# Seven block products in place of eight in the second halves of two feed-forwards, and the modulation sums spread eight, four and four

### What is the reference?

```python
def swiglu(h, w_gu, w_down):
    g, u = jnp.split(h @ w_gu, 2, axis=-1)
    return (jax.nn.silu(g) * u) @ w_down

for layer in range(DEPTH_2):
    last = layer == DEPTH_2 - 1
    mx = jnp.split(jax.nn.silu(c) @ ada_w[layer] + ada_b[layer], N_MOD, axis=-1)
    mc = jnp.split((jax.nn.silu(c_ctx) @ ada_w[layer] + ada_b[layer])[None, :], N_MOD, axis=-1)
    x = x + 0.5 * mx[2][:, None] * swiglu(modulate(rms_norm(x), mx[0], mx[1]), ffn1_w_gu[layer], ffn1_w_down[layer])
    ctx = ctx + 0.5 * mc[2][:, None] * swiglu(modulate(rms_norm(ctx), mc[0], mc[1]), ffn1_w_gu[layer], ffn1_w_down[layer])
    ...
    x = x + 0.5 * mx[8][:, None] * swiglu(modulate(rms_norm(x), mx[6], mx[7]), ffn2_w_gu[layer], ffn2_w_down[layer])
    if not last:
        ...
        ctx = ctx + 0.5 * mc[8][:, None] * swiglu(modulate(rms_norm(ctx), mc[6], mc[7]), ffn2_w_gu[layer], ffn2_w_down[layer])
```

### What does the change do?

In the second half of the second and third feed-forward, the product of gate and up weights with the tokens is cut into a 2x2 by 2x2 block product (gate and up, by two halves of the 1024 features; two halves of the features by two halves of the tokens) and made by Winograd's form of Strassen's scheme: seven block products, of 12 matmuls each and 256 tokens wide, in place of eight, and one more matmul that marks its place in PSUM as written. For every chunk VectorE makes three sums of weight quarters and a changed quarter in place, and all are split again into high and low parts. Partial sums in PSUM are copied by ScalarE where two results share one. The combined activations are made once for each of the two feed-forwards (`blend`), beside the down chunks of its first half, in storage that the modulation sums use at other times. So no modulation sums lie beside the seven products; the groups are eight, four and four in place of six, five and five. One of the four weight slots and one of the three high-part slots serve the sums while the seven products run. Semaphores are shared, and some tables lie at other addresses.

The diff, cut to its core (slot tables, addresses, semaphore aliases and some helpers are left out):

```diff
@@ -27,18 +27,23 @@
 N_MOD = 9
 MOD_W = D
 MOD_PLAN = [(0, m) for m in range(2, N_MOD)] + [(1, m) for m in range(N_MOD)]
-PLAN_FROM = (0, 6, 11, 16)
-SIX_SUMS_AT = {(0, 5): 0, (0, 9): 1, (1, 0): 2, (1, 3): 3, (1, 7): 4, (1, FT_HALF + 1): 5}
-FIVE_SUMS_AT = {(0, 5): 0, (0, 9): 1, (1, 0): 2, (1, 5): 3, (1, 9): 4}
-SUMS_AT = (SIX_SUMS_AT, FIVE_SUMS_AT, FIVE_SUMS_AT)
-TURN_AT = [{(h, j + 1): g for (h, j), g in at.items()} for at in SUMS_AT]
-FIVE_UNITS = {(h, j): [KT * 3 * h + 2 * (j - 1), KT * 3 * h + 2 * j - 1] for h in range(2) for j in range(1, KT + 1)}
-FIVE_UNITS.update({(0, FT_HALF + i): [2 * KT + i] for i in range(KT)})
-SIX_UNITS = {(0, j): [2 * (j - 1), 2 * j - 1] for j in range(1, FT_HALF)}
-SIX_UNITS.update({(0, FT_HALF + i): [20 + i] for i in range(4)})
-SIX_UNITS.update({(1, j): [26 + 2 * j, 27 + 2 * j] for j in range(1, FT_HALF)})
-SIX_UNITS[1, 0] = [24, 25, 26, 27]
-UNITS_AT = (SIX_UNITS, FIVE_UNITS, FIVE_UNITS)
+PLAN_FROM = (0, 8, 12, 16)
+EIGHT_TURNS = {(0, 6): 0, (0, 10): 1, (0, FT_HALF + 6): 2, (1, 1): 3, (1, 5): 4, (1, 8): 5, (1, FT_HALF + 2): 6}
+LAST_TURN = {(0, 2): -1}
+FOUR_TURNS = {**LAST_TURN, (0, 6): 0, (0, 10): 1, (0, FT_HALF + 6): 2}
+TURN_AT = (EIGHT_TURNS, FOUR_TURNS, FOUR_TURNS, LAST_TURN)
+def in_turn(counts):
+    units = iter(range(sum(n for half in counts for n in half)))
+    return {(h, j): [next(units) for _ in range(n)] for h, half in enumerate(counts) for j, n in enumerate(half) if n}
+EIGHT_UNITS = in_turn(([0] + [2] * 10 + [1, 1, 2, 1, 2, 1, 2, 1, 2], [2, 2, 2, 3, 2, 2, 2, 3, 2, 2, 2] + [0, 1, 1, 2, 1, 2]))
+FOUR_UNITS = in_turn(([0] + [2] * 10 + [1, 1, 2], [0] * FT_HALF + [0, 1, 2, 2, 2, 1]))
+UNITS_AT = (EIGHT_UNITS, FOUR_UNITS, FOUR_UNITS, {})
 MODT = N_MOD * KT
 ADA_W = 512
 ADA_GROUPS = [ADA_W]
...
+SEVEN = (1, 2)
+FFN_LENGTH = 2 * len(FFN_CHUNKS)
+MIXER_CHUNKS = 9
+FFN_AT = (FIRST_CHUNKS, FIRST_CHUNKS + FFN_LENGTH + MIXER_CHUNKS, FIRST_CHUNKS + 2 * FFN_LENGTH + MIXER_CHUNKS)
+QUARTER = CHUNK // 4
+SUMS, PAIRS, BLENDS, COPIES = 3, 6, 4, 4
...
+        def corner(x, kh, half):
+            return x[:, 4 * kh:4 * kh + 4, :].rearrange("p k (v h n) -> p k v h n", v=2, h=2)[:, :, :, half, :]
+        def blended(x):
+            return x[:, :, :].rearrange("p k (v n) -> p k v n", v=2)
+        def quarter(x, i):
+            return x[:, QUARTER * i:QUARTER * (i + 1)]
...
+            def last_weights(f, n):
+                pool.wait_ge(E["alone_done"], 1 + 2 * FT_HALF * (SEVEN.index(f) + 1))
+                mod_weights(n - 8, n - 4)
+                after_ffn(2, {0: (n - 4, n - 3), 1: (n - 3, n - 1), 2: (n - 1, n)})
...
+            if 1 in SEVEN:
+                mod_weights(units[1] + 2, units[2] - 8)
+                last_weights(1, units[2])
+            else:
+                mod_weights(units[1] + 2, units[2])
+                after_ffn(2)
+            mod_weights(units[2], units[3] - 8)
+            last_weights(2, units[3])
+            pool_tables(units[3])
             even_squares(1)
...
+            def blend(f, step):
+                (h5, l5), (h4, l4), (h7, l7) = ([blended(x) for x in pair_] for pair_ in BLEND_F)
+                low5, low4, low7 = (blended(pair_[1]) for pair_ in BLEND)
+                made5, made4, made7 = (blended(pair_[0][:].bitcast(F32)) for pair_ in BLEND)
+                high, low_ = hH[:].bitcast(F32), hL[:].bitcast(F32)
+                b12_low = corner(HF32[1], 0, 1)
+                if step == 0:
+                    ve.wait_ge(E["mod_summed"], PLAN_FROM[f] + BLENDS - 1)
+                    V.tensor_tensor(l5, corner(high, 0, 0), corner(high, 0, 1), ALU.subtract)
+                    link(V.tensor_tensor(h5, corner(low_, 0, 0), corner(low_, 0, 1), ALU.subtract))
+                    V.tensor_tensor(l5, l5, h5, ALU.add).then_inc(E["mixed_ready"], 1)
+                    t.next("mixed_ready")
+                elif step == 1:
+                    ve.wait_ge(E["mixed_ready"], t.n["mixed_ready"])
+                    V.tensor_tensor(l4, l5, corner(high, 1, 1), ALU.add)
+                    link(V.tensor_tensor(h4, corner(low_, 1, 1), corner(low_, 1, 0), ALU.subtract))
+                    link(V.tensor_tensor(l4, l4, corner(high, 1, 0), ALU.subtract))
+                    V.tensor_tensor(l4, l4, h4, ALU.add).then_inc(E["mixed_ready"], 1)
+                    t.next("mixed_ready")
+                    ve.wait_ge(E["mixed_high"], mixed_before(f) + step)
+                    V.tensor_tensor(low5, l5, made5, ALU.subtract).then_inc(E["mixed_low"], 1)
+                elif step == 2:
+                    V.tensor_tensor(l7, corner(high, 1, 1), corner(high, 0, 1), ALU.subtract)
+                    link(V.tensor_tensor(h7, corner(low_, 1, 1), corner(low_, 0, 1), ALU.subtract))
+                    V.tensor_tensor(l7, l7, h7, ALU.add).then_inc(E["mixed_ready"], 1)
+                    t.next("mixed_ready")
+                    ve.wait_ge(E["mixed_high"], mixed_before(f) + step)
+                    V.tensor_tensor(low4, l4, made4, ALU.subtract).then_inc(E["mixed_low"], 1)
+                elif step == 3:
+                    ve.wait_ge(E["mixed_ready"], t.n["mixed_ready"])
+                    link(V.scalar_tensor_tensor(b12_low, l7, -1.0, corner(high, 0, 0), ALU.mult, ALU.subtract))
+                    V.tensor_tensor(b12_low, b12_low, corner(low_, 0, 0), ALU.subtract).then_inc(E["mixed_ready"], 1)
+                    t.next("mixed_ready")
+                    ve.wait_ge(E["mixed_high"], mixed_before(f) + step)
+                    V.tensor_tensor(low7, l7, made7, ALU.subtract).then_inc(E["mixed_low"], 1)
+                else:
+                    ve.wait_ge(E["mixed_high"], mixed_before(f) + step)
+                    V.tensor_tensor(corner(hL, 0, 1), b12_low, corner(high, 0, 1), ALU.subtract).then_inc(E["mixed_low"], 1)
+            def weight_sums(f, u):
+                s = t.take()
+                ve.wait_ge(raw_loaded[s], t.at(f"fill{s}") * 32)
+                raw = RAW[s][t.lo_at[s]]
+                base, made = sums_before(f), 3 * u
+                one, two, four = (SUM[(made + i) % PAIRS] for i in range(3))
+                if u >= 2:
+                    ve.wait_ge(E["sums_used"], base + 3 * (u - 2) + 2)
+                V.tensor_tensor(one[:], quarter(raw, 2), quarter(raw, 3), ALU.add).then_inc(E["mixed_ready"], 1)
+                V.tensor_tensor(quarter(raw, 2), quarter(raw, 2), quarter(raw, 0), ALU.add).then_inc(E["mixed_ready"], 1)
+                ve.wait_ge(E["mixed_ready"], t.next("mixed_ready"))
+                V.tensor_tensor(two[:], one[:], quarter(raw, 0), ALU.add).then_inc(E["mixed_ready"], 1)
+                if u >= 2:
+                    ve.wait_ge(E["sums_used"], base + 3 * (u - 2) + 3)
+                ve.wait_ge(E["mixed_ready"], t.next("mixed_ready", 2))
+                V.tensor_tensor(four[:], two[:], quarter(raw, 1), ALU.add).then_inc(E["mixed_ready"], 1)
+                t.next("mixed_ready")
+                return s
+            def low_quarters(s):
+                ve.wait_ge(hi_done[s], t.next(f"split{s}"))
+                ve.wait_ge(E["mixed_ready"], t.n["mixed_ready"])
+                at = t.lo_at[s]
+                V.tensor_tensor(LO[s][at][:], RAW[s][at][:], HI[t.hi[s]][t.hi_at[s]][:].bitcast(F32), ALU.subtract)\
+                    .then_inc(lo_done[s], 1)
+            def low_sums(f, u):
+                for i in range(3):
+                    n = 3 * u + i
+                    ve.wait_ge(E["mixed_high"], mixed_before(f) + BLENDS + n + 1)
+                    V.tensor_tensor(SUM_LO[n % PAIRS][:], SUM[n % PAIRS][:], SUM_HI[n % PAIRS][:].bitcast(F32), ALU.subtract)\
+                        .then_inc(E["mixed_low"], 1)
+            def seven_gate_up(f):
+                N, seen = FT_HALF, FT_HALF * SEVEN.index(f)
+                for u in range(N + 1):
+                    gate, up = T[(u - 1) % 2], T[2 + (u - 1) % 2]
+                    if u < N:
+                        low_sums(f, u)
+                    if u > 0:
+                        q = (u - 1) % 2
+                        ve.wait_ge(E["product_copied"], START["product_copied"] + COPIES * (seen + u))
+                        V.tensor_tensor(up[:, S:], up[:, S:], B[2 * q + 1][:, S:], ALU.add)
+                        products()
+                        link(V.tensor_tensor(up[:, :S], up[:, :S], B[2 * q + 1][:, :S], ALU.add))
+                    if u + 1 < N:
+                        s = weight_sums(f, u + 1)
+                    else:
+                        prep(FFN_CHUNKS[u + 1])
+                    if u > 0:
+                        got("silu_ready")
+                        V.scalar_tensor_tensor(up[:], up[:], -1.0, gate[:], ALU.mult, ALU.mult).then_inc(E["gated"], 1)
+                        t.next("gated")
+                    if u + 1 < N:
+                        low_quarters(s)
+                    if u > 0:
+                        got("hid_high")
```

(199 more changed lines are left out.)

49 lines of the change are left out of this document (32 added, 17 removed).

### What did one profiled run look like?

One profiled execution on the slowest core, in us unless ns is written; L12 is line 12 of the kernel. 1 busy time (PEld: TensorE's weight loads), 2 busy tenths in 40 slices (PEclk: granted clock), 3 DMA queues, 4 the chain that ended last, 5 costly groups with the idle time before them and its releaser, 6 DMA issues.

```text
span 2110.7 us, 32243 instructions
## 1 busy us (share of the span) xinstructions
PE 2023.9 (96%) x13718; PEld 1707.6 (81%) x13718; DVE 1396.9 (66%) x1826; ACT 676.9 (32%) x918; POOL 244.5 (12%) x286
## 2 busy tenths in 40 slices
PE   8999988887999999999999999999999999989998
PEld 7888985554888888886798888889888888868998
DVE  6887553333888599356579668738866874666565
ACT  6554421111421211245532112124211212464343
POOL 1000002321100010400121000031100104001000
PEclk9999999999999999999999999999999999999999
DMA  9646769999656565332136455435645544315674
GB/s 282 213 171 204 249 256 391 412 408 402 202 184 188 154 200 161 109 100 66 41 100 201 139 169 180 127 109 151 197 138 166 180 137 123 120 47 159 182 195 123
DMA packets 384124, 387.19 MB, mean 183 GB/s; under 512 B 18041, under 2 KB 351342, under 8 KB 371566
## 3 DMA queue, kind: packets, MB, share of 16 engines
q1 hardware_dynamic: 355438, 304.31, 44.5%
q0 software_dynamic: 27952, 79.77, 11.4%
q10 hardware_dynamic: 592, 1.05, 0.1%
HBM read 430.68 MB, written 1.05 MB: 205 GB/s over the span
## 4 chain that ended last, share of the span: by engine, by line
PE 79%; DVE 10%; DMA 7%; ACT 2%; issue 1%; POOL 1%; SPq 0%; DVEq 0%; POOLq 0%; ACTq 0%
PE B L2037 23%; PE B L2039 23%; PE B L2038 23%; DMA WB<-in_w 5%; PE B L2497 2%; DVE R L858 2%; PE B L2867 1%; DVE HF L1241 1%; PE B L2532 1%; PE B L2841 1%; DMA W<-in_w 1%; PE B L2852 1%; DVE hL L1229 1%; DVE LO0R L847 1%; DMA W<-in_w,ROWS 0%
## 5 line engine op out<-in xcount | busy, mean ns | idle before, releaser
L2037 PE MATMUL B<-hH,HI 128*128 128x512 f32 x992 | 388.3, 391 | 0.8 <-DVE LO L847 0.8
L2039 PE MATMUL B<-hH,LO 128*128 128x512 f32 x992 | 386.2, 389 | 0.0
L2038 PE MATMUL B<-hL,HI 128*128 128x512 f32 x992 | 386.0, 389 | 0.0
L935 DVE SCALAR_TENSOR_TENSOR MACC<-MADW,CS,MACC 128x1024 f32<-128x1024 f32 x224 | 277.4, 1279 | 7.9 <-DMA MADW<-in_ada_w 2.4
L1596 ACT ACTIVATE HI<-RAW 128x2048 fp32r<-128x2048 f32 (+3 forms) x112 | 181.6, 1621 | 199.7 <-PE B L2039 160.7
L1819 ACT ACTIVATE T<-B 128x512 f32<-128x512 f32 (+1 forms) x88 | 48.0, 545 | 596.3 <-PE B L2039 596.1
L847 DVE TENSOR_TENSOR LO<-RAW,HI 128x2048 fp32r<-128x2048 f32 (+3 forms) x112 | 215.0, 1920 | 16.1 <-ACT HI L1596 12.8
L2037 PEld LDWEIGHTS B<-hH,HI 128*128 128x128 f32 x992 | 186.2, 188 | 39.8 <-DVE LO L847 1.0
L2039 PEld LDWEIGHTS B<-hH,LO 128*128 128x128 f32 x992 | 186.2, 188 | 39.0
L2038 PEld LDWEIGHTS B<-hL,HI 128*128 128x128 f32 x992 | 186.3, 188 | 38.1
L1332 DVE SCALAR_TENSOR_TENSOR XC<-B,MOD,XC 128x256 f32<-128x256 f32 x136 | 60.6, 479 | 195.3 <-PE B L2039 195.1
(11 more groups left out here) (528 smaller groups left out, 4735.5 us busy)
## 6 DMA issues: line engine op xcount, KB each, us to landing
MADW<-in_ada_w POOLq DMA_DIRECT2D x128, 512.0 KB, 3.7
RAW<-in_ffn_w_gu SPq DMA_DIRECT2D x120, 512.0 KB, 5.1
W<-in_w SPq DMA_DIRECT2D x31, 1024.0 KB, 10.8
WB<-in_w SPq DMA_DIRECT2D x28, 1024.0 KB
WA<-in_w SPq DMA_DIRECT2D x17, 1024.0 KB, 10.4
RAW<-in_ffn_w_down SPq DMA_DIRECT2D x36, 384.0 KB, 3.7
RAW<-in_ffn_w_down SPq DMA_DIRECT2D x36, 320.0 KB, 4.2
WAHEAD<-in_w SPq DMA_DIRECT2D x11, 1024.0 KB, 14.7
```

The lines of the kernel that those rows point to most:

```text
L935: ins = V.scalar_tensor_tensor(MACC[:, v, :], MADW[n % 2][:], c, MACC[:, v, :], ALU.mult, ALU.add)
L2037: mm(o, wh, xh, start=first, stop=False, **more)
L2038: mm(o, wh, xl, start=False, stop=False, **more)
L2039: return mm(o, wl, xh, start=False, stop=last, **more)
```

### How fast was the old version?

| what | value |
| --- | --- |
| time, median of 3 runs | 2112.68 us (2111.96 to 2115.13) |
| span of the profiled execution | 2110.7 us |
| PE, matmuls, busy share of the span | 96% |
| DVE (VectorE) | 66% |
| ACT (ScalarE) | 32% |
| POOL (GpSimd) | 12% |
| chain that ended last, by engine | PE 79%, DVE 10%, DMA 7% |

### What happened to the run time?

About level: a run takes 0.33% more time than it did.

The changed kernel took 2120.96 us (median of six runs) beside 2112.79 us before: a ratio of 1.0033, with a 95% interval of 1.0021 to 1.0044. It is slower by a third of a per cent. The profiled execution's span is 2117.7 us, 7.0 us over that of before.

A forecast was written before the change was run, and what follows sets the result against it. TensorE was taken to set the pace, with VectorE and ScalarE close to it. 25 us gained in the chunks, less 14 us of low-part waits and perhaps 2 us more, made 9 us faster: 2104 us, between 2090 and 2119.

The forecast's parts named there:

- The chunk of seven products: Gate and up chunks: 9.75 us each in place of 10.9 us, TensorE setting the pace, VectorE and ScalarE close to it.
- The forecast gain of 25 us: Gain over the 22 gate and up chunks at 9.75 us each; 28 us at most if TensorE alone counted.
- The way in which it was to end slower: Engine handoffs stretch each seven-product chunk to 10.6 us; 22 chunks gain 6 us, 16 us stalls stay: 2122 us; slower, chance 0.21.
- The entrance: Down chunks ahead of the seven products: VectorE's units and blends delay low parts, some 7 us per feed-forward, 14 us in two.
- the second one: Wait for the low part of the down chunk after the fifth, forecast 1 us late, behind one of 5 to 6 us.
- The exits: Eight late modulation units at the two exits, with eight groups in the first feed-forward: perhaps 2 us more together.
- the late unit's price: VectorE's time for a late modulation unit at the exits; the only unit price given was 2.56 us, for units at the entrance.

### Why the prediction of 9 us faster was wrong

The main cause of the outcome: the seven products gave back what they should, 13.1 us in each of two feed-forwards, but their operands take the storage of the modulation sums, and these moved to two places where VectorE had no room for them, the down chunks ahead of the seven products (the entrance) and those behind (the exit). There TensorE waited for low parts of weights. The entrances lost 15.7 us, the exits 14.6 us and the first feed-forward 4.3 us, more than was gained. With the modulation groups spread as in the changed kernel, but eight products, the kernel took 2128.76 us beside 2114.12 us. With the four units (two sums each) just ahead of the combined activations and five of GpSimd's six squares at each exit taken away from the changed kernel, it took 2098.0 us, a ratio of 0.9923 to the kernel before, where the changed kernel's is 1.0033.

**The chunk of seven products: right.** The forecast was 9.75 us a chunk in place of 10.9 us, with VectorE and ScalarE just fast enough. The trace shows 9.69 us, TensorE busy all through, VectorE at 88%. The gate and up stage went from 120.98 to 106.55 us; as the small matmuls of three modulation groups left it too, 1.3 us of this is not the products'. The forecast gain of 25 us came out at 26.3 us. The way in which it was to end slower, a chunk stretched to 10.6 us by handoffs, did not happen: that its time, 2122 us, is almost the one measured is luck.

**The entrance: right in place, and in size partly by luck.** The forecast was 7 us lost in each feed-forward, in two waits of 5 to 6 us and 1 us, as four units, a transpose and a reduction end just ahead of the operations that combine the activations (the blends), and these stand ahead of the next low part in VectorE's order. The down chunks there became 7.5 and 8.2 us longer. VectorE's timeline in the changed kernel, 1185 to 1240 us (start, us, engine, line, operation; in brackets the idle time before):

```profile
1211.08 2.47 DVE L1047 SCALAR_TENSOR_TENSOR MACC<-MADW,CS,MACC 128x1024 f32<-128x1024 f32 x2
1214.24 2.48 DVE L1047 SCALAR_TENSOR_TENSOR MACC<-MADW,CS,MACC 128x1024 f32<-128x1024 f32 x2 [0.69 <-DMA MADW<-in_ada_w]
1216.76 2.31 DVE L1052 STREAM_TRANSPOSE MACC<-MACC 128x2048 f32<-128x2048 f32 x1
1219.11 2.29 DVE L1053 TENSOR_REDUCE MADT<-MACC 128x64 f32<-128x2048 f32 x1
1221.31 0.87 DVE L1444 SCALAR_TENSOR_TENSOR XC<-B,MOD,XC 128x256 f32<-128x256 f32 x2
1222.10 1.21 DVE L1471 TENSOR_TENSOR BLEND_F<-hH 128x1024 f32<-128x1024 f32 x1
1223.23 1.22 DVE L1472 TENSOR_TENSOR BLEND_F<-hL 128x1024 f32<-128x1024 f32 x1
1224.48 1.22 DVE L1473 TENSOR_TENSOR BLEND_F<-BLEND_F,BLEND_F 128x1024 f32<-128x1024 f32 x1
1225.62 1.62 DVE L959 TENSOR_TENSOR LO<-RAW,HI 128x1408 fp32r<-128x1408 f32 x1
```

From 1211 to 1227 us VectorE is idle for 0.7 us, and TensorE, done with its chunk at about 1222 us, starts the next one when the last line ends. With the four units taken out the 5.0 us wait was gone and the kernel took 2110.05 us, 0.9984 of the kernel before. With the units but without blends the same stage lost 2.5 us.

The wait of 5.0 us is the only one there; the second one did not come. Some two microseconds of the loss are TensorE's clock, which the forecast did not have. TensorE's clock in the changed kernel, windows view (stretch, its length, busy us and count of PE, PEld, DVE, ACT and POOL, granted clock, DMA share, GB/s):

```profile
1221.00:1223.00 2.00, 1.31 (x6) 0.75 (x4) 2.00 (x4) 0.00 (x0) 0.00 (x0) 1.00 0.00 0
1223.00:1225.00 2.00, 0.00 (x0) 0.00 (x0) 1.97 (x3) 0.00 (x0) 0.00 (x0) 0.83 0.00 0
1225.00:1227.00 2.00, 0.00 (x0) 0.00 (x0) 2.00 (x2) 1.26 (x2) 0.00 (x0) 0.50 0.00 0
1227.00:1230.80 3.80, 3.50 (x8) 2.81 (x9) 3.77 (x6) 1.06 (x1) 0.00 (x0) 0.50 0.02 4
1230.80:1236.00 5.20, 5.20 (x23) 4.26 (x22) 4.64 (x4) 2.33 (x2) 0.00 (x0) 0.97 0.00 0
```

In the idle time the granted clock fell from 1.00 to 0.50. The next nine 512-wide matmuls started 0.43 us apart in place of 0.227 us, which is 1.8 us on top of the wait; in the third feed-forward twelve did, 2.4 us.

**The exits: the step that failed.** The forecast put the late units of both exits and the eight groups of the first feed-forward together at "perhaps 2 us". The exits became 8.1 and 6.5 us longer and the first feed-forward 4.3 us, 18.9 us in all. Most of the exits' loss is the late units: with seven of eight left out of each exit the kernel took 2110.51 us, 0.9985 of the kernel before, and the exits were 6.3 and 4.6 us shorter. The other 1.8 us of each exit had no term in the forecast: TensorE waits 1.6 us for a low part whose down weights were loaded only when the last of the seven products was done. The term that failed is the late unit's price. The only price of a unit in the forecast is 2.56 us, two sums of 1.28 us, which is its time beside gate and up chunks (28 sums of 1280 ns on average); GpSimd does nothing but issue 14 loads there. At the exit GpSimd squares the features that the next normalization needs. Groups by shape in the changed kernel, 1384 to 1424 us, VectorE and then GpSimd:

```profile
L1047 DVE SCALAR_TENSOR_TENSOR MACC<-MADW,CS,MACC 128x1024 f32<-128x1024 f32 x14 | 23.4, 1713 | 1.1 <-DMA MADW<-in_ada_w 0.8
```

```profile
L754 POOL TENSOR_TENSOR R<-XC 128x512 f32<-128x512 f32 x4 | 9.0, 2257 | 9.1 <-DVE XC L1444 9.0
L757 POOL TENSOR_TENSOR T<-T,R 128x512 f32<-128x512 f32 x3 | 6.5, 2154 | 0.2
```

The same sum takes 1.71 us on average, singles between 1.27 and 2.46 us. Two units of four sums are then 6.9 us, and with a residual of 0.9 us and a low part of 1.6 us VectorE has 9.4 us to do in a down chunk that takes TensorE 7.5 us. It falls behind chunk by chunk until the transpose and the reduction, 4.6 us more, make TensorE wait 3.4 us. With five of the six squares taken away the sum was back at 1.28 us, and the kernel took 2111.6 us, 0.9988 of the kernel before, in place of 1.0033.

The same wait of 3.4 us cost less in the third feed-forward than in the second. The windows view behind each of them, second and third:

```profile
1426.00:1428.00 2.00, 2.00 (x12) 2.00 (x11) 2.00 (x2) 0.00 (x0) 2.00 (x1) 0.50 0.16 40
1794.00:1797.00 3.00, 3.00 (x29) 3.00 (x27) 3.00 (x2) 0.00 (x0) 2.92 (x2) 1.00 0.02 5
```

In the second the granted clock fell to 0.50, and the last two down tiles took 18.06 us in place of 16.31 us; in the third it stayed at 1.00, and they took 16.47 us.

So the sum takes 1.28 us without the squares and 1.71 us with them; what stretches it inside the chip, these runs do not show. GpSimd's additions took 2.15 us beside the sums, and 1.29 us at the same place in the kernel before, which has no sums there. The four squares of the group above took 2.06 to 2.35 us, but 2.29 us in the kernel before as well, so the late sums are not what makes them long. Kernel before, GpSimd's timeline, 1370 to 1440 us:

```profile
1393.34 2.29 POOL L655 TENSOR_TENSOR R<-XC 128x512 f32<-128x512 f32 x1 [5.20 <-DVE XC L1332]
1395.71 1.29 POOL L658 TENSOR_TENSOR T<-T,R 128x512 f32<-128x512 f32 x1
```

**A first reading of the trace that fell.** The chain of waits of the changed kernel at the exit, 1376 to 1430 us (start, us, what):

```profile
1389.40 3.66 DVE MACC L1047 x2
...
1395.38 4.22 DVE MACC L1047 x2
...
1400.15 4.64 DMA MADW<-in_ada_w
...
1404.81 3.91 DVE MACC L1047 x2
...
1409.27 4.38 DMA MADW<-in_ada_w
...
1413.68 4.16 DVE MACC L1047 x2
```

It goes through three loads of modulation weights of 4.4 to 4.9 us each (the first lies ahead of these lines), as if two buffers were too few. But VectorE's idle time before these sums was only 1.1 us, of which loads ended 0.8 us. With the last six loads left out and all sums kept, the kernel took 2121.79 us: no gain. The pairs of sums of 3.7 to 4.2 us, in place of 2.5 us, were the price.

The first feed-forward's 4.3 us are seen, not tested: TensorE waits 1.5 us for a low part behind the third group's transpose, and 2.2 us at its end for GpSimd, whose squares now start only after the last late sum. With the groups spread in the same way and eight products, both are there again, 2.0 and 2.2 us.

### What carries over to other kernels?

When a change moves work of an engine with slack overall, price it in the stretch where it lands: VectorE had a third of the span free before, and the moved and added work still cost some 16 us at the entrances and 11 us at the exits, because the low part that TensorE needs next stood behind the moved work in VectorE's order: at the entrance it started at 1225.62 us, after units, transpose, reduction and blends, and VectorE had been idle for 0.7 us since 1211 us. Take an operation's time from a stretch in which the same other engines are busy: one sum was 1.28 us where GpSimd only issued loads and 1.71 us beside its squares. A load on the chain of waits is not the cause until the idle time in front of its consumer says so. And price the wait of TensorE with the clock that follows it: behind the wait of 5.0 us it stood at 0.50 and cost another 1.8 us.

### What did the runs show of the hardware that was not expected?

VectorE's sum of 1024 words became longer where a tensor operation of GpSimd ran at the same time. In the changed kernel, at the exit of the second feed-forward, two sums with none beside them, from 1386.4 us on, took 1.28 us each. The one that started at 1389.40 us took 2.46 us, with a square of GpSimd from 1389.72 to 1390.77 us. Of the four from 1395.3 us on, the first two took 2.06 and 2.30 us, with a square and an addition of GpSimd beside them until 1398.5 us, and the last one, from 1400.9 us on, 1.28 us with none. With five of the six squares left out, each of the 14 sums took 1.27 to 1.28 us.

GpSimd's additions went up as well: in the changed kernel the three beside the late sums took 2.15 us on average, and the last one, at 1431.45 us with VectorE idle, 1.29 us.

After the wait of TensorE of 5.0 us in the second feed-forward the granted clock stayed at 0.50 for another 3.8 us, from 1227.3 to about 1231.1 us, which made the wait dearer by 1.8 us. Of two waits of 3.4 us, one was followed by a clock of 0.50 (at 1426 to 1429 us) and the other by one of 1.00 (at 1792 to 1800 us).

A ScalarE copy of 256 words from PSUM into PSUM took 0.37 us (20 copies of 368 ns at 1260 to 1360 us in the changed kernel), hardly less than one from PSUM into SBUF (10 copies of 374 ns and 9 of 384 ns).
